# Another first matrix outside the weight ring, no combine in the first expert set, and a reordered start and end, in an attention and mixture-of-experts trunk

## The edit

In the first turn of the ring, gate 0 now goes into piece 0, and up 0 goes to the place outside. `pick` moves out of that place's memory, so the selection for the second set is made right after the routing; `chosen[1]` and `picked` move too. The first set has no combine on TensorE: ScalarE clears the two banks once, and VectorE adds them as before. The gather of the first expert moves behind its down product, and GpSimd's two clears go. At the start the parameter table is first in SyncE's queue, ScalarE issues the first four chunks of x, the warm-up has 40 matmuls, and the first chunk is multiplied part by part. At the end each half tile is stored by itself.

```diff
 def piece_of(n):
-    if n == 0:
-        return OUTSIDE
+    if n <= 1:
+        return (0, OUTSIDE)[n]
     return n - 1 if n <= RING + 1 else (n - RING - 2) % RING
...
-        pick = halves[:, :, 2 * D:2 * D + 512].rearrange("p b (t s) -> p b t s", t=TILES)
+        pick = region_k[:, 2 * D:2 * D + 2 * 512].rearrange("p (b t s) -> p b t s", b=2, t=TILES)
...
-        WARM = 36
+        WARM = 40
+        TURNED_BY_ACT = 4
...
-            load_turned(0)
-            load_first_w(0)
             sp.dma_start(par_sb[:, 0:FIRST], params[:, 0:FIRST]).then_inc(params_in, 16)
-            for c in range(1, CHUNKS):
-                load_turned(c)
+            for c in range(CHUNKS):
+                if c >= TURNED_BY_ACT:
+                    load_turned(c)
                 load_first_w(c)
...
-            load(0)
+            load(1)
...
             for t in range(TILES):
-                sp.wait_ge(added, rounds * (2 * EXPERTS) + (2 * t + 4))
-                sp.dma_start(out[t * P:(t + 1) * P, :], resid[:, t, :]).then_inc(out_stored, 16)
+                for half in range(2):
+                    columns = slice(half * 512, (half + 1) * 512)
+                    sp.wait_ge(added, rounds * (2 * EXPERTS) + (2 * t + half + 3))
+                    sp.dma_start(out[t * P:(t + 1) * P, columns], resid[:, t, columns]).then_inc(out_stored, 16)
...
-                for c in range(CHUNKS):
+                def first_chunk(left, right, first):
+                    for t in range(TILES):
+                        mm(bank[proj_bank(t)][:, :], left[:, 0, t * P:(t + 1) * P], right[0][:, 0, :],
+                           start=first, stop=False)
+
+                pe.wait_ge(hT_hi_done, 1)
+                pe.wait_ge(even_hi_done, 1)
+                first_chunk(hT_hi, slot_hi, True)
+                pe.wait_ge(even_split_done, 1)
+                first_chunk(hT_hi, slot_lo, False)
+                pe.wait_ge(hT_done, 1)
+                first_chunk(hT_lo, slot_hi, False)
+                for c in range(1, CHUNKS):
...
-                        if what == (1 if first_turn and done == 0 else 0):
+                        if what == 0 and not first_set:
                             (the two combines)
...
-                    if e == 0:
-                        pe.wait_ge(pick_done, sets + 2)
-                    pe.wait_ge(xT_done, done + 3)
-                    gather(e, pick[:, other])
+                    def gather_next():
+                        ...
+                    if not (first_set and e == 0):
+                        gather_next()
...
                     last.then_inc(down_psum, 1)
+                    if first_set and e == 0:
+                        gather_next()
...
         def _(act):
+            for c in range(TURNED_BY_ACT):
+                act.dma_start(turned[:, c, :], x_turned[:, c * SEQ:(c + 1) * SEQ]).then_inc(turned_in[c], 16)
...
+            fn(bank[COMBINE_BANK[0]][:, :], const("logmult"), ACT.Copy, scale=0.0).then_inc(cleared, 1)
+            act.wait_ge(cleared, 1)
+            fn(bank[COMBINE_BANK[1]][:, :], const("logmult"), ACT.Copy, scale=0.0).then_inc(combine_psum, 2 * SET)
...
+            split_first_w(0)
+            split_turned(0)
+            for c in range(1, CHUNKS):
+                split_turned(c)
+                split_first_w(c)
...
             ve.tensor_scalar(counts_i[:, 0:1], rounds_f, float(ITERS), None, ALU.mult).then_inc(routing_done, 1)
+            pick_set(1, SET).then_inc(pick_done, 1)
...
-            dve.wait_ge(gate_psum, 1)
-            pick_set(1, SET).then_inc(pick_done, 1)
...
-            gp.memset(y_rows[:, 0, :], 0.0).then_inc(y_done_dve, 1)
-            pool.wait_ge(y_done_dve, 1)
-            pool.wait_ge(gate_psum, 1)
-            gp.memset(spread, 0.0).then_inc(spread_done, 1)
...
             pool.wait_ge(pick_done, 1)
+            pool.wait_ge(up_psum, 1)
             gate_set(0, 0)
```

More of the change, by code:

```diff
@@ L82, in piece_of @@
 def piece_of(n):
-    if n == 0:
-        return OUTSIDE
+    if n <= 1:
+        return (0, OUTSIDE)[n]
     return n - 1 if n <= RING + 1 else (n - RING - 2) % RING
 def load_for(piece):
-    return piece + 1
+    return piece + 1 if piece > 0 else 0
 def earlier_fills(n):
@@ L219, in trunk @@
         y_rows = halves[:, :, D:2 * D]
-        pick = halves[:, :, 2 * D:2 * D + 512].rearrange("p b (t s) -> p b t s", t=TILES)
-        behind = 2 * D + 512
+        pick = region_k[:, 2 * D:2 * D + 2 * 512].rearrange("p (b t s) -> p b t s", b=2, t=TILES)
+        behind = 2 * D
         pick_gated = outside[:, behind:behind + 512].rearrange("p (t s) -> p t s", t=TILES)
@@ L228, in trunk @@
         AHEAD = 2 * SET
-        kept = behind
+        kept = 2 * D + 2 * 512
         rank = region_k[:, kept:kept + TILES * (EXPERTS + AHEAD)].rearrange("p (t e) -> p t e", t=TILES)
@@ L250, in trunk @@
         logits_at = scratch_at + D
-        logits = smalls[:, logits_at:logits_at + TILES * (GROUPS + EXPERTS)].rearrange("p (t n) -> p t n", t=TILES)
+        logits_end = logits_at + (TILES - 1) * (GROUPS + EXPERTS)
+        logits = smalls[:, logits_at:logits_end].rearrange("p (t n) -> p t n", t=TILES - 1)
+        picked_at = logits_end + TILES * EXPERTS
+        picked_end = picked_at + TILES * EXPERTS // 2
+        assert picked_end <= scratch_at + 3 * 512 + LOGITS_PAST
         scaled = rview(TILES, GROUPS + EXPERTS)
@@ L265, in trunk @@
         first = [rview(TILES), rview(TILES)]
-        chosen = [rview(TILES, EXPERTS, under=GATES), rview(TILES, EXPERTS, under=GATES)]
+        chosen = [rview(TILES, EXPERTS, under=GATES),
+                  smalls[:, logits_end:picked_at].rearrange("p (t e) -> p t e", t=TILES)]
         gap = rview(TILES, under=GATES)
@@ L272, in trunk @@
         gated = x2T_flat[:, 0:TILES * EXPERTS].rearrange("p (t e) -> p t e", t=TILES)
-        picked = rview(TILES * EXPERTS // 2, under=GATES).bitcast(BF16).rearrange("p (t e) -> p t e", t=TILES)
+        picked = smalls[:, picked_at:picked_end].bitcast(BF16).rearrange("p (t e) -> p t e", t=TILES)
         fullest = rview(1)
@@ L386, in trunk @@
         y_done_dve = sem("y_done_dve")
+        cleared = sem("cleared")
         combine_psum = sem("combine_psum")
@@ L569, in _ @@
             for t in range(TILES):
-                sp.wait_ge(added, rounds * (2 * EXPERTS) + (2 * t + 4))
-                sp.dma_start(out[t * P:(t + 1) * P, :], resid[:, t, :]).then_inc(out_stored, 16)
-            sp.wait_ge(out_stored, 16 * TILES)
+                for half in range(2):
+                    columns = slice(half * 512, (half + 1) * 512)
+                    sp.wait_ge(added, rounds * (2 * EXPERTS) + (2 * t + half + 3))
+                    sp.dma_start(out[t * P:(t + 1) * P, columns], resid[:, t, columns]).then_inc(out_stored, 16)
+            sp.wait_ge(out_stored, 16 * 2 * TILES)
         @block.tensor
@@ L599, in project_first_block @@
                                              hT_lo[:, c, t * P:(t + 1) * P], slot_hi[c // 2][:, c % 2, :],
-                                             slot_lo[c // 2][:, c % 2, :], c == 0, c == CHUNKS - 1)
+                                             slot_lo[c // 2][:, c % 2, :], False, c == CHUNKS - 1)
                         if c == CHUNKS - 1:
@@ L847, in set_pass @@
                 this, other = sets % 2, (sets + 1) % 2
+                first_set = first_turn and sets == 0
                 for e in range(SET):
@@ L890, in set_pass @@
                                 combine(e, half, this, to=COMBINE_BANK[half])
-                    if e == 0:
-                        pe.wait_ge(pick_done, sets + 2)
-                    pe.wait_ge(xT_done, done + 3)
-                    gather(e, pick[:, other])
+                    def gather_next():
+                        if e == 0:
+                            pe.wait_ge(pick_done, sets + 2)
+                        pe.wait_ge(xT_done, done + 3)
+                        gather(e, pick[:, other])
+                    if not (first_set and e == 0):
+                        gather_next()
                     pe.wait_ge(hidden_done, done + 1)
@@ L1098, in _ @@
             act.sem_inc(y_done_act, 1)
+            act.sem_inc(spread_done, 1)
             with act.Fori(0, passes) as it:
@@ L1137, in split_lo, with split_turned @@
                 last.then_inc(split_done, 1)
-            for c in range(CHUNKS):
+            def split_turned(c):
                 dve.wait_ge(hT_hi_done, c + 1)
@@ L1142, in _, with split_first_w @@
                                  ).then_inc(hT_done, 1)
+            def split_first_w(c):
                 dve.wait_ge((even_hi_done, hi_done)[c % 2], c // 2 + 1)
@@ L1382, in _ @@
             dve.sem_inc(added, 2)
+            dve.sem_inc(y_done_dve, 1)
             find_ranks(slice(0, TILES - 1), 1)
@@ L1491, in _ @@
                                      ALU.mult).then_inc(prob_done, 1)
-            pool.wait_ge(routing_done, 1)
-            pool.wait_ge(gexp_done, 1)
```

(5 more changed lines are left out.)

## What the kernel has to compute

```python
SEQ, D_MODEL, N_EXPERTS, EXPERT_FF = 512, 1024, 64, 512      # float32, batch 1
h = rms_norm(x, norm_mix)
x = x + dilated_attention_mixer(h, w_in, q_gain, k_gain, w_out)   # 16 heads of 64, three dilated branches
h = rms_norm(x, norm_ffn)
# hierarchical_moe(h, ...)
g_logits = xf @ w_group + b_group;  grp = top-1 of 8 groups;  p_grp = its softmax probability
top_v, top_i = top-2 of the 8 experts of that group (xf @ w_expert + b_expert)
gates = p_grp * softmax(top_v)
y = (silu(xb @ w_gate[e]) * (xb @ w_up[e])) @ w_down[e]      # for each expert e, its tokens
x = x + sum over the two experts of gate * y
```

## Where the time went without the edit

| | before |
|---|---|
| median of 3 runs | 1207.55 us (1206.99 to 1208.95) |
| the profiled execution: time, span | 1207.31 us, 1205.5 us |
| TensorE busy, mean granted clock | 977.4 us (81%), 0.945 |
| VectorE, ScalarE, GpSimd busy | 397.9, 256.2, 93.2 us |
| DMA over the span | 427.33 MB, 354 GB/s |
| the chain that ended last | DMA 63%, TensorE 32% |
| projections, attention and routing | to about 290 us |
| first projection matmul | 6.85 us |
| first reload of the ring issued, second | 293.65 us, 299.76 us |

### One profiled run, no edit

How to read it: one execution, slowest core, us unless ns; L and a number is a source line. 1 busy time by engine, 2 the same in 40 slices (tenths; PEclk the granted TensorE clock), 3 DMA queues, 4 the chain that set the end, 5 groups by cost and what they waited for, 6 DMA issues and landing times.

```text
span 1205.5 us, 30301 instructions
## 1 busy us (share of the span) xinstructions
PE 977.4 (81%) x13378; PEld 722.2 (60%) x13378; DVE 397.9 (33%) x894; ACT 256.2 (21%) x630; POOL 93.2 (8%) x94
## 2 busy tenths in 40 slices
PE   9999999999997777777777777777777767777777
PEld 7777777777775555555555554555555555555554
DVE  5766446446332222222222222222222222122223
ACT  7445554453111010101010111101010101010100
POOL 0000453441000000000000000000000000000000
PEclk9999999999999899898998989988899999899999
DMA  8322215518999999999999999999999999999996
GB/s 312 104 72 70 71 37 243 210 71 321 418 424 426 426 428 428 428 428 429 427 429 427 429 428 429 427 429 428 429 427 430 428 429 427 429 428 429 428 429 263
DMA packets 36010, 427.33 MB, mean 354 GB/s; under 512 B 3968, under 2 KB 4096, under 8 KB 11008
## 3 DMA queue, kind: packets, MB, share of 16 engines
q1 hardware_dynamic: 35968, 426.73, 84.4%
HBM read 424.62 MB, written 2.10 MB: 354 GB/s over the span
## 4 chain that ended last, share of the span: by engine, by line
DMA 63%; PE 32%; DVE 2%; ACT 2%; issue 1%; SPq 0%; DVEq 0%
DMA ring<-w_gate 62%; PE bank L878 9%; PE bank L585 4%; PE bank L587 4%; PE bank L586 4%; PE bank L838 2%; PE bank L693 2%; PE bank L664 1%; PE bank L677 1%; PE bank L833 1%; PE bank L912 1%; PE bank L740 1%; DVE slot_lo L1132 1%; ACT regions L1016 1%; PE bank L634 0%
## 5 line engine op out<-in xcount | busy, mean ns | idle before, releaser
L878 PE MATMUL bank<-ring,regions 128*32 128x128 f32 x8128 | 293.6, 305 | 182.8 <-DMA ring<-w_gate 162.9
L878 PEld LDWEIGHTS bank<-ring,regions 128*32 128x32 f32 x8128 | 252.7, 123 | 263.7 <-DMA ring<-w_gate 140.7
L1429 DVE TENSOR_TENSOR regions<-regions,bank 128x512 f32<-128x512 f32 x136 | 93.5, 687 | 358.0 <-PE bank L838 358.0
L838 PE MATMUL bank<-regions 128*128 (+1 forms) x272 | 147.4, 669 | 1.3 <-DVE regions L1454 1.3
L912 PE MATMUL bank<-ring,regions 128*32 128x256 f32 x2048 | 123.8, 382 | 29.8 <-ACT regions L1107 26.2
L1105 ACT ACTIVATE regions<-bank 128x128 f32<-128x128 f32 x64 | 17.7, 277 | 550.8 <-PE bank L878 550.8
L833 PE MATMUL bank<-regions 128*128 (+1 forms) x1024 | 131.2, 281 | 0.0
L833 PEld LDWEIGHTS bank<-regions 128*128 128x128 f32 x1024 | 119.2, 191 | 13.0 <-issue 13.0
L912 PEld LDWEIGHTS bank<-ring,regions 128*32 128x32 f32 x2048 | 66.0, 109 | 71.6 <-ACT regions L1107 43.7
L1454 DVE COPY regions<-bank 32x256 f32<-32x256 f32 x128 | 54.3, 424 | 116.0 <-PE bank L912 115.1
L838 PEld LDWEIGHTS bank<-regions 128*128 128x128 f32 x272 | 52.8, 216 | 59.5 <-issue 59.5
(11 more groups left out here) (164 smaller groups left out, 819.1 us busy)
## 6 DMA issues: line engine op xcount, KB each, us to landing
ring<-w_up SPq DMA_DIRECT2D x64, 2048.0 KB, 26.8
ring<-w_down SPq DMA_DIRECT2D x63, 2048.0 KB, 27.3
ring<-w_gate SPq DMA_DIRECT2D x61, 2048.0 KB, 26.1
ring<-w_pairs SPq DMA_DIRECT2D x24, 512.0 KB, 4.3
ring<-w_gate SPq DMA_DIRECT2D x4, 1024.0 KB, 7.5
ring<-x_turned SPq DMA_DIRECT2D x8, 256.0 KB, 6.3
ring<-w_pairs SPq DMA_DIRECT2D x8, 256.0 KB, 6.6
regions<-x SPq DMA_DIRECT2D x4, 512.0 KB, 11.5
```

The source lines that it names most:

```text
L838: return mm(bank[to][:, :], spread[:, t, :], y_rows[:, at, half * 512:(half + 1) * 512], start=True, stop=True).then_inc(combine_psum, 1)
L878: last = mm(bank[2 + e % 2][SLOTS * j:SLOTS * (j + 1), what * P:(what + 1) * P], xT[:, 0, k, SLOTS * e:SLOTS * (e + 1)], held_at(n)[:, k * ...
L1429: return ve.tensor_tensor(part, part, bank[b][:, :], ALU.add)
```

## On the chip

The kernel needs nearly the same time, 0.15% less.

Over 17 runs of each kernel the changed kernel took 1205.76 us (median, 1203.74 to 1207.33) and the kernel before 1207.53 us (1206.06 to 1209.10): a ratio of 0.9985 with a 95% interval of 0.9978 to 0.9991. The kernel is faster, by 1.8 us, where 5.3 us had been forecast, and the time lies outside the range (1199.5 to 1204.8).

The account below looks back on a forecast made before the run. The prediction took the weight stream to bound the kernel from about 310 us and TensorE before that. Gaps 2.9, start 2.0 and tail 0.5 summed to 5.4 us: 1207.55 - 5.4 = 1202.2 us, range 1199.5 to 1204.8.

Parts of the forecast that it names:

- third term: At the kernel's end: a last store of half the bytes saves about 0.5 us.
- The stream as the bound, and where it has gaps: Weight stream bounds from about 310 us; gaps from 290 to 310 us lose 3.4 us, at the first two ring reloads.
- I expect 2.9 of the 3.4 us back: Weight stream, 290 to 310 us: first reload issued 1.9 us earlier, down 0 about 2.5 us earlier, regaining 2.9 us.
- 2.0 us in all: Before the first projection: earlier table and high parts first save about 1.5 us; with longer warm-up, 2.0 us.
- the rival that the prediction had named: At the start, x chunks delay weight chunk 0; then earlier selection delays gate 0, gaps remain; ends near 1208 us.
- The tail: After the last add, up to the span's end: a half-size last store saves about 0.5 us.

## Looking back

### Why the prediction was wrong

The main cause: the end of a weight stream is set by the slowest of the 16 DMA engines, and closing the gaps moved that one by only about 0.4 us, though the average engine gained 1.3 us. The prediction had counted 2.9 us at the end. Added to that, the new start brought 0.2 to 0.55 us where 2.0 us had been counted. Only the third term, the stores, came as forecast.

**The stream as the bound, and where it has gaps: right.** From 350 to 1180 us it moves 428 GB/s in both traces. The first two reloads of the ring moved from 293.65 and 299.76 us to 291.67 and 297.00 us, close to the 1.9 and 2.5 us foreseen. The second reload, behind the missing combine and gather, gave the larger part: with the first reload alone held until up 0 again, the mean engine lost 0.3 to 0.5 us of its 1.3 us, and the end of the stream did not move visibly.

**"I expect 2.9 of the 3.4 us back": the step that failed, in two parts.** First, the gap closed only by half: 1.6 us of shortfall remained between 290 and 310 us. The prediction had an issue ahead of the drain leave no gap. The reload was issued at 291.67 us, and the last prefetched piece landed between 293.2 and 295.8 us, one engine after the other. Still the rate was 303 and 287 GB/s in the two microseconds from 293 us. The engines were busy then (share 1.10 and 0.93), but with slow packets: the reload's first packets begin 1.4 us after the issue, and nine of its first sixteen take 1.2 to 1.95 us, against 0.61 us for a 16 KB packet within the stream. That this is the whole of the 1.6 us was not tested.

Second, what was closed did not arrive. Measured from the issue of a load near 276 us that follows the last output projection, the last weight piece reached the mean engine after 913.3 and 913.0 us before and after 911.8 and 911.9 us with the change, two profiles each. But the slowest of the 16 engines stood 1.54 and 1.57 us behind the mean before, and 2.33 and 2.52 us with the change. It landed the piece after 914.8 and 914.6 us before and 914.1 and 914.4 us changed. TensorE's last wait for weights ends within 0.05 us of the slowest engine's part, in every profile. With the experts' part of the change alone, start and stores as before, the slowest landed after 914.5 us and the kernel took 1206.71 us against 1207.32, a ratio of 0.9994 (0.9984 to 1.0004).

That fetches of instructions set engines back was shown by adding some: eight expert sets of TensorE written out instead of looped, the same work with 46 more fetches of 16 KB of instructions, took 1213.32 us, 7.6 us more than the changed kernel. The slowest engine ended 6.75 us behind the mean, and the 16 landings fell into two groups of eight with 9.3 us between them; the earlier group had lost nothing. In the seven other profiles the later eight landed 2.5 to 3.2 us behind the earlier eight in the mean, which suggests that both kernels pay for the fetches that they have. The lag, the slowest engine's distance from the mean, grows in steps behind single fetches: in the changed kernel from 1.7 to 2.7 us over the fetch at 376.2 us, in the second profile of the kernel before from 0.8 to 2.0 us over the one at 359.3 us.

Why the lag is about 0.9 us larger with the change is open. A fetch that falls into a gap might cost nothing, and closing the gaps would then make it cost. The traces don't show that: in the kernel before, the lag rose from 1.5 to 2.5 us over the fetch at 300.7 us, which falls into its second gap, and once the gaps were past, at the landings between 311 and 315 us, it was 2.4 us there and 1.1 us in the changed kernel (1.5 and 1.9 us in the second profiles). In the four profiles with the first reload let go and the loop as it was, a step of 0.9 to 1.3 us came only later, between 357 and 397 us, and the second profile of the kernel before has such a step too, at 362 us. Which fetch falls on an engine that is already late may be chance: two profiles stand against five.

The Trainium skill, in "DMA: Bandwidth & Descriptors", section "Why a DMA increments its semaphore by 16 and not by 1", says that a transfer's engines finish independently and that only the full 16 means that all has landed. The traces agree: the 16 landings of one piece lay 3.5 to 5.2 us apart in the seven profiles without added fetches, and TensorE waited for the last. The Trainium skill's page "Runtime: NRT & Kernel Launch", section "Instruction fetch mechanics", says that instructions are refilled in blocks of 16 KiB and calls the cost of crossing a block "mostly hidden". The block size agrees; the cost does not, in a kernel that is bound by DMA: 46 blocks, 7.6 us.

**"2.0 us in all" for the start: failed.** The prediction let the first weight chunk arrive as early as before and took a wait off behind it. Four x chunks on a second queue run beside the weights, and ScalarE began on chunk 0 at 5.95 us (5.21 before); the first projection matmul moved from 6.85 to 6.82 us. At the load issued near 276 us the changed kernel was 0.24 and 0.55 us ahead in the two pairs of profiles. With the x chunks back on SyncE and the rest of the start kept, the first matmul came at 5.92 us, that load 1.24 us before the kernel before at the same clock, and the kernel took 1204.31 us, ratio 0.9982 (0.9972 to 0.9992) against before. The longer warm-up did not reliably spare the matmuls at the lower clock either: that stretch is there in some profiles of both kernels and not in others, and is worth 1.1 to 1.4 us. Of the rival that the prediction had named, this first half came true; its second did not, as gate 0 started 13.3 us after the load near 276 us in both kernels and so was not delayed by the earlier selection.

**The tail: right.** From the last gate wait to the end it took 23.9 us before and 23.3 us with half-tile stores, 0.6 us less where 0.5 had been forecast.

The parts add up to the spans of the profiles. In the first pair the start gave 0.24 us, the stream up to the last gate wait 0.68 and the tail 0.58, in all 1.5 us; in the second pair 0.55, 0.18 and 0.57, in all 1.3 us. The measured difference of the medians is 1.8 us, and its interval, 1.1 to 2.7 us, holds both.

The chances were the same mistake once more: 0.90 had gone to more than 0.2% faster and 0.08 to within 0.2%, where the kernel came out (0.15%). Three terms were added as if each reached the end in full, though the first was a saving on a resource with 16 parts and the second a wait behind another wait.

### What to carry to other kernels

Where a DMA stream bounds a kernel, its end is that of the slowest engine: read the 16 landings of a late transfer, and count a closed gap in full only if the slowest engine has it too. Code that TensorE fetches during such a stream is a cost: eight sets written out instead of looped cost 7.6 us here, with the loop's branches already saved. Before you move a load to a second queue, ask which transfer of the first queue shares the engines with it and who waits for that one.

### What the runs showed of the hardware

- Instruction fetches of TensorE (16 KB each) went to eight of the 16 DMA engines in turn and cost each about 1.5 us in a full stream, though the packet itself took about 1.1 us; a 16 KB packet of the stream takes 0.61 us. The lag stays to the end: in the changed kernel the spread was 4.6 us at 383 us and 4.7 us at 1190 us. The fetches stopped at about 426 us with the loop, and at 905 us with eight sets written out ahead of it.
- In the changed kernel the first reload was issued 2.2 us before the last prefetched piece had landed on the mean engine, and the rate still fell to 303 and 287 GB/s for two microseconds, with the engines' busy share at 1.10 and 0.93.
- In three of eight profiles early matmuls of the projection ran for 2.7 to 3.4 us at the lower clock: 0.63 us each in place of 0.39, in the kernel before from 8.1 to 11.5 us (granted clock 0.52 and 0.62 in its two windows), in the changed kernel from 6.8 to 9.5 us, where the windows have 7 matmuls from 8 to 10 us against 10 in its second profile, although they give the clock as 1.00. In the two pairs of profiles the load near 276 us then came 1.1 and 1.4 us later. Warm-ups of 36 and of 40 matmuls had both cases.
- A store of 256 KB landed 2.0 us after its issue and one of 512 KB after 2.6. "DMA: Bandwidth & Descriptors", section "Anatomy of one DMA — SWDGE (gpsimd) path", in the Trainium skill, has, for transfers that GpSimd issues, a fixed part and a part of bytes / 436 GB/s; by that second part the difference would be an estimated 0.6 us. These stores are issued by SyncE, and the traces have the same 0.6 us.
